# First norm's weight and bias on VectorE, two blocks of the last norm in the down stage, x loaded earlier

## What was changed

The eight products and sums of `aff1` go from GpSimd to VectorE and from the third to the tenth `Fg`/`Fu` pair on (they keep their order). Blocks 0 and 1 of the last norm (`nrm2`, `aff2`, `out`) go from the end of `D` and the start of the merge into the second half of `D`; blocks 2 and 3 stay in the merge. The weight and bias rows of the last norm get places of their own, in `QA` and `VI`, and the bias row no longer lies in `hT`. The row of `g1` is loaded at merge group 0 and not 12, and the rows of x at groups 10, 13, 17 and 20 and not 14, 17, 20 and 23. The units of `pace` see `aff1` with a cost. The load of `ln1w` inside the merge falls away after the first tile, as that row stays in its slot.

```diff
--- before.py
+++ after.py
@@ -55,7 +55,7 @@
         "O": (1.73, 0.0, 1.9), "T1": (0.44, 0.3, 0.3), "Fg": (1.73, 0.6, 0.6), "Fu": (1.73, 0.0, 0.6), "wbf": (0.8, 0.1, 0.1),
         "QK": (0.32, 1.14, 0.0), "mk": (0.0, 0.0, 0.4), "fin": (0.0, 0.0, 1.1), "yT": (0.25, 0.0, 0.4),
         "rT": (0.22, 0.5, 0.0), "rA": (0.22, 0.0, 0.6), "rK": (0.22, 0.0, 0.65), "rO": (0.45, 0.6, 0.0), "rS": (0.0, 0.0, 1.1),
-        "N2": (0.0, 0.0, 0.6), "N3": (0.25, 0.5, 0.0), "nrm1": (0.0, 1.24, 0.0), "nrm2": (0.0, 1.24, 0.0), "aff2": (0.0, 0.0, 1.25),
+        "N2": (0.0, 0.0, 0.6), "N3": (0.25, 0.5, 0.0), "nrm1": (0.0, 1.24, 0.0), "nrm2": (0.0, 1.24, 0.0), "aff2": (0.0, 0.0, 1.25), "aff1": (0.0, 0.0, 1.25),
         "conv": (0.0, 0.35, 0.15), "e": (0.0, 1.2, 0.7), "scan": (0.0, 0.0, 1.1), "cum": (0.25, 0.0, 0.7)}
 
 
@@ -205,11 +205,9 @@
         m += [(k, i, q, dl) for k in ("BA", "BB") for q in (2, 3) for dl in (0, 1)]
         side = []
         if i:
-            side += [(0, ("aff2", i - 1, 0, 0)), (1, ("nrm2", i - 1, 2)), (1, ("aff2", i - 1, 1, 0)), (2, ("nrm2", i - 1, 3)),
-                     (2, ("aff2", i - 1, 2, 0)), (3, ("aff2", i - 1, 3, 0))]
-            side += [(3 + 2 * s4, u) for s4 in range(4) for u in (("aff2", i - 1, s4, 1), ("out", i - 1, s4))]
-            side += [(12, ("bcl", i, 0, "g1")), (12, ("bcl", i, 1, "ln1w"))]
-            side += [(14 + 3 * s4, ("ldx", i, s4)) for s4 in range(4)]
+            side += [(0, ("bcl", i, 0, "g1")), (0, ("nrm2", i - 1, 2)), (1, ("aff2", i - 1, 2, 0)), (1, ("nrm2", i - 1, 3)),
+                     (2, ("aff2", i - 1, 2, 1)), (2, ("out", i - 1, 2)), (4, ("aff2", i - 1, 3, 0)), (5, ("aff2", i - 1, 3, 1)), (5, ("out", i - 1, 3))]
+            side += [(p, ("ldx", i, s4)) for s4, p in enumerate((10, 13, 17, 20))]
         if not last:
             side += [(1 + kc, ("ldxT", i + 1, kc)) for kc in range(8)]
             side += [(23, ("conv", i + 1, kc)) for kc in range(8)]
@@ -257,13 +255,14 @@
             L += rf[:k]
             f = rf[k:]
         for k, s4 in enumerate(range(4)):
-            z = 2 + 2 * k + (8 if i == 0 else 0)
+            z = 9 + 2 * k + (2 if i == 0 else 0)
             f.insert(f.index(("Fg", i, z)), ("aff1", i, s4, 0))
             f.insert(f.index(("Fu", i, z)), ("aff1", i, s4, 1))
         if i == 0:
             f = spread(f, [[(k, p)] for p in range(20, 24) for k in ("ada", "adb")], 8, 36)
-        f.insert(f.index(("Fg", i, 17)), ("bcl", i, 0, "g2"))
-        f.insert(f.index(("Fg", i, 17)), ("bcl", i, 1, "ln2w"))
+        f.insert(f.index(("Fg", i, 19)), ("bcl", i, 0, "g2"))
+        f.insert(f.index(("Fg", i, 18)), ("bcl", i, 3, "ln2w"))
+        f.insert(f.index(("Fg", i, 19)), ("bcl", i, 2, "ln2b"))
         d = []
         for nh in range(1 if last else 2):
             for r in ((0, 1), (2, 3)):
@@ -271,7 +270,6 @@
                 d += [("D", i, nh, g, s4) for s4 in r for g in (4, 5)]
         if last:
 
-            d.insert(2, ("bcl", i, 2, "ln2b"))
             for s4 in range(4):
                 d += [("D", i, 1, g, s4) for g in range(5)]
                 if s4:
@@ -279,9 +277,10 @@
                 d.append(("D", i, 1, 5, s4))
             L += f + d + [("nrm2", i, 3), ("aff2", i, 3, 0), ("aff2", i, 3, 1), ("out", i, 3)]
             break
-        d.insert(d.index(("D", i, 1, 5, 2)), ("nrm2", i, 0))
-        d.insert(d.index(("D", i, 1, 5, 3)), ("nrm2", i, 1))
-        d.append(("bcl", i, 0, "ln2b"))
+        k = d.index(("D", i, 1, 0, 2))
+        late = {3: [("nrm2", i, 0)], 5: [("aff2", i, 0, 0)], 6: [("aff2", i, 0, 1), ("out", i, 0), ("nrm2", i, 1)],
+                8: [("aff2", i, 1, 0)], 9: [("aff2", i, 1, 1), ("out", i, 1)]}
+        d = d[:k] + [x for n, u in enumerate(d[k:]) for x in late.get(n, []) + [u]]
         ahead = f + d
     return L
 
@@ -466,8 +465,8 @@
     slot_free = [[] for _ in range(NSLOT)]
     stage_free = [[] for _ in range(NSTG)]
     pt_free = [[] for _ in range(8)]
-    bc_free = [[], [], []]
-    bc_in = [None, None, None]
+    bc_free = [[], [], [], []]
+    bc_in = [None, None, None, None]
     pv = [None, None]
     dbank = [None] * 4
     last_cast = []
@@ -546,7 +545,8 @@
             T["x", i, s4] = tick("x%d" % s4, 16)
         elif k == "bcl":
             i, slot, what = a
-            u.free = bc_free[slot] if slot < 2 else [T["GBlast", i]]
+
+            u.free = bc_free[slot] + ([T["rO", min(i + 1, NTI - 1), 3]] if slot > 1 else [])
             bc_free[slot] = []
             if what in ("g1", "g2"):
                 u.free = u.free + [("mr%d_%d" % (what == "g2", r), 16) for r in range(4)]
@@ -593,7 +593,7 @@
                 u.war = T.get(("PVlast", i - 1))
                 u.done = tick("a_copy")
             elif kind == "I":
-                u.war = T.get(("rO", i - 1, 3))
+                u.war = [T.get(("rO", i - 1, 3)), T.get(("aff2", i - 2, 3, 0))]
                 u.done = tick("a_copy")
             else:
                 u.war = T.get(("BBlast", i - 1))
@@ -794,16 +794,15 @@
             T["T1pe", i] = u.pe
         elif k in ("aff1", "aff2"):
             i, s4, part = a
-            u.pool = k == "aff1"
-            slot = 1 - part
-            if k == "aff2" and i == NTI - 1 and part:
-                slot = 2
+            u.pool = False
+            slot = 1 - part if k == "aff1" else 3 - part
             u.bc = bc_in[slot]
             u.slot = slot
             u.wait = T[k, i, s4] if part else (T["T1pe", i] if k == "aff1" else T["nrm2", i, s4])
-            u.done = tick("p_aff" if u.pool else "v_xaff")
+            u.done = tick("v_xaff")
             bc_free[slot] = [x for x in bc_free[slot] if x[0] != u.done[0]] + [u.done]
             T[k, i, s4] = u.done
+            T[k, i, s4, part] = u.done
         elif k == "out":
             i, s4 = a
             u.wait = T["aff2", i, s4]
@@ -1016,13 +1015,14 @@
     YB = v2(PT.bitcast(F32)[:])
     YB = [YB[:, h * 512:(h + 1) * 512] for h in range(4)]
     Gf = v2(G.bitcast(F32)[:])
-    hTf = v2(hT.bitcast(F32)[:])[:, 0:D]
+    QAf = v2(QA.bitcast(F32)[:])
+    VIf = v2(VI.bitcast(F32)[:])
 
     def block(t):
         return TMP[:, t, :] if t < NTMP else FB[:, t - NTMP, :]
 
     def bcv(slot):
-        return bc[:, slot, :] if slot < 2 else hTf
+        return bc[:, slot, :] if slot < 2 else QAf if slot == 2 else VIf
 
     def xst(kc):
         return FB[:, 3, :] if kc == 7 else Gf[:, 2048 + kc * 512:2048 + (kc + 1) * 512]
@@ -1279,7 +1279,7 @@
                     act.wait_ge(u.war, *u.stage)
                     e.copy(out=KT[:, i % NT, n, :], in_=ps[u.b][:, :]).then_inc(sem(u.done), 1)
                 elif kind == "I":
-                    act.wait_ge(u.war)
+                    act.wait_ge(*u.war)
                     e.copy(out=VI[:, n, :], in_=ps[u.b][:, :]).then_inc(sem(u.done), 1)
                 elif kind == "G":
                     act.wait_ge(T["KA", i, n])
@@ -1515,7 +1515,7 @@
                 dve.wait_ge(u.pe, u.war, T["mod2"])
                 e.tensor_scalar(out=h2T[:, kc, :], in0=ps[u.b][:, :], scalar1=mod2[:, s, kc:kc + 1], scalar2=mod2[:, s, 8 + kc:9 + kc],
                                 op0=ALU.mult, op1=ALU.add).then_inc(sem(u.done), 1)
-            elif k == "aff2" and not u.pool:
+            elif k in ("aff1", "aff2"):
                 i, s4, part = a
                 dve.wait_ge(u.bc, u.wait)
                 e.tensor_tensor(out=xres[:, s4, :], in0=xres[:, s4, :], in1=bcv(u.slot), op=ALU.add if part else ALU.mult).then_inc(sem(u.done), 1)
@@ -1611,10 +1611,6 @@
                 e.tensor_tensor(out=r1, in0=r1, in1=mhalf[:, 0:1], op=ALU.pow).then_inc(sem(u.r[1]), 1)
                 pool.wait_ge(u.r[1])
                 e.tensor_scalar(out=nmr[:, s4:s4 + 1], in0=mv[:, s4, 0:1], scalar1=r1, scalar2=-1.0, op0=ALU.mult, op1=ALU.mult).then_inc(sem(u.r[2]), 1)
-            elif k in ("aff1", "aff2") and u.pool:
-                i, s4, part = a
-                pool.wait_ge(u.bc, u.wait)
-                e.tensor_tensor(out=xres[:, s4, :], in0=xres[:, s4, :], in1=bcv(u.slot), op=ALU.add if part else ALU.mult).then_inc(sem(u.done), 1)
             elif k == "out":
                 i, s4 = a
                 s, t = divmod(i, NT)
```

## What the kernel has to compute

```python
x = layer_norm(ALPHA * x + (1.0 + g1) * (merged @ w_out[l]), ln1_w[l], ln1_b[l])
h = x * (1.0 + sc2) + sh2
ffn = (jax.nn.silu(h @ w_ffn_gate[l]) * (h @ w_ffn_up[l])) @ w_ffn_down[l]
x = layer_norm(ALPHA * x + (1.0 + g2) * ffn, ln2_w[l], ln2_b[l])
```

## Where the time went without the edit

| what | us |
|---|---|
| median of 3 runs | 4559.34 |
| lowest and highest | 4558.56, 4562.61 |
| the profiled execution, own time | 4575.56 |
| its span, slowest core (6) | 4574.0 |
| spans of the 8 cores | 4546.1 to 4574.0 |
| PE busy | 4380.9 (96%) |
| ACT busy | 2457.0 (54%) |
| DVE busy | 2194.4 (48%) |
| POOL busy | 837.2 (18%) |

### Its profile

One profiled execution on the slowest core, in us unless ns is written; L12 is line 12 of the kernel. 1 busy time (PEld: TensorE's weight loads), 2 busy tenths in 40 slices (PEclk: granted clock), 3 DMA queues, 4 the chain that ended last, 5 costly groups with the idle time before them and its releaser, 6 DMA issues.

```text
span 4574.0 us, 88867 instructions; the slowest of 8 cores (4546.1 to 4574.0 us)
## 1 busy us (share of the span) xinstructions
PE 4380.9 (96%) x30236; PEld 2083.0 (46%) x30236; DVE 2194.4 (48%) x4002; ACT 2457.0 (54%) x4084; POOL 837.2 (18%) x959
## 2 busy tenths in 40 slices
PE   7798999999999999999999999999999999999987
PEld 3343444444444444444444444444444444444443
DVE  4364644545354453542646454453635436254254
ACT  4344453554656657578424345355465674857831
POOL 1021121302012030130121213030211302113020
PEclk8899999999999999999999999999999999999999
DMA  9989746355373553633646463644636346363253
GB/s 312 297 296 323 244 127 202 133 153 181 125 209 107 156 165 100 205 114 102 217 145 213 138 208 125 199 152 128 214 112 207 116 129 203 103 194 119 94 180 129
DMA packets 212131, 786.29 MB, mean 172 GB/s; under 512 B 24122, under 2 KB 24242, under 8 KB 200436
## 3 DMA queue, kind: packets, MB, share of 16 engines
q1 hardware_dynamic: 201716, 746.72, 51.6%
q0 software_dynamic: 9984, 33.89, 2.0%
HBM read 713.40 MB, written 67.13 MB: 171 GB/s over the span
## 4 chain that ended last, share of the span: by engine, by line
PE 86%; DMA 6%; ACT 2%; issue 2%; DVE 2%; SPq 1%; POOL 0%; DVEq 0%; ACTq 0%; POOLq 0%
PE ps L1201 25%; PE ps L1210 13%; PE ps L1055 13%; PE ps L1113 9%; PE ps L1110 7%; PE ps L1233 7%; PE ps L1220 6%; PE ps L1177 3%; DMA ring<-wts_s 3%; DMA V<-wts 2%; ACT PT L1344 1%; PE ps L1192 1%; DMA wts_s<-ring 1%; SPq L1650 0%; DMA y<-xres 0%
## 5 line engine op out<-in xcount | busy, mean ns | idle before, releaser
L1344 ACT ACTIVATE PT<-ps,nb 128x512 bf16<-128x512 f32 (+3 forms) x2304 | 1314.2, 655 | 443.5 <-PE ps L1220 439.4
L1201 PE MATMUL ps<-h2T,ring 128*128 128x512 bf16 x5632 | 1292.7, 381 | 20.1 <-ACT ring L1260 11.8
L1201 PEld LDWEIGHTS ps<-h2T,ring 128*128 128x128 bf16 x5632 | 525.9, 98 | 605.3 <-issue 40.1
L1210 PE MATMUL ps<-ring,G 128*128 128x512 bf16 x2816 | 648.6, 380 | 3.7 <-ACT ring L1260 3.2
L1524 DVE SCALAR_TENSOR_TENSOR TMP<-TMP,ps 128x512 f32<-128x512 f32 x352 | 242.1, 688 | 754.1 <-ACT TMP L1336 753.9
L1113 PE MATMUL ps<-hT,ring 128*128 128x512 bf16 x2048 | 480.5, 383 | 12.4 <-DVE TMP L1504 6.2
L1609 POOL TENSOR_SCALAR rstd<-mv 128x1 f32<-128x1 f32 x128 | 61.1, 477 | 2208.1 <-DVE mv L1511 2208.1
L1055 PE MATMUL ps<-hT,ring 128*128 128x512 bf16 x2048 | 456.9, 381 | 1.3 <-ACT ring L1260 1.2
L1233 PEld LDWEIGHTS ps<-V,PT 128*128 128x128 bf16 x8448 | 291.7, 97 | 231.5 <-issue 230.2
L1504 DVE TENSOR_TENSOR TMP<-ps,bc 128x512 f32<-128x512 f32 x256 | 174.6, 682 | 460.2 <-PE ps L1210 338.8
L1210 PEld LDWEIGHTS ps<-ring,G 128*128 128x128 bf16 x2816 | 260.6, 98 | 284.3 <-issue 7.8
(11 more groups left out here) (168 smaller groups left out, 4062.0 us busy)
## 6 DMA issues: line engine op xcount, KB each, us to landing
ring<-wts_s SPq DMA_DIRECT2D x960, 512.0 KB, 4.5
KT<-wts SPq DMA_DIRECT2D x32, 1024.0 KB, 20.3
V<-wts SPq DMA_DIRECT2D x32, 1024.0 KB, 20.9
wts_s<-ring SPq DMA_DIRECT2D x64, 512.0 KB, 20.9
xres<-x SPq DMA_DIRECT2D x64, 512.0 KB, 18.5
y<-xres POOLq DMA_DIRECT2D x64, 512.0 KB, 9.9
G<-xT SPq DMA_DIRECT2D x112, 256.0 KB, 9.7
bc<-modrow SPq DMA_DIRECT2D x32, 512.0 KB, 10.1
```

Of the source, the lines that this page charges most:

```text
L1201: last = e.matmul(ps[u.b][:, :], lhsT=w[:, kc, (fc % 2) * 128:(fc % 2 + 1) * 128], rhs=h2T[:, kc, :], start=kc == 0, stop=kc == 7)
L1210: last = e.matmul(ps[u.b][:, :], lhsT=G[:, fc, s4 * 128:(s4 + 1) * 128], rhs=w[:, fc - 4 * g, :], start=fc == 0, stop=fc == 21)
L1344: e.activation(out=PT[:, sl + x, q0:512], in_=ps[b][:, q0:512], func=AF.Exp, bias=nb[:, kt, 2 * hp + x:2 * hp + x + 1]).then_inc(sem(u.e[x ...
```

## On the chip

Change in run time: +0.8%.

The kernel after takes 4597.28 us, against 4559.35 us before (medians): the ratio is 1.008, 95% interval 1.0067 to 1.0094. It is slower by 38 us, where 10 us less were forecast, and lies outside the range of 4532 to 4564. Runs in which the cores of one die showed a lower clock are left out of every comparison of times here, and where the profiled execution of an experiment was such a one, a core of the other die is read.

A forecast was written before the change was run, and what follows sets the result against it. The prediction took TensorE to bound the kernel, with only its idle time to be won. Its terms, 6.5 + 3 + 3 - 2 = 10.5 us, took 4559.3 to about 4549 us, range 4532 to 4564.

The forecast's parts named there:

- every other unit keeps its place: Whole kernel: not written in the prediction, whose sum has no term for new places of the attention.
- TensorE bounds the kernel, only its idle time can be won: Whole kernel: TensorE is busy for 96% of the span and 86% of the chain of waits.
- The first norm's products are neutral by their own length on either engine: First norm: 128 products, 299.7 us on GpSimd, about 156 us on VectorE, neither on the path by its own length.
- Half of the 0.86 us per tile that TensorE lacks beside these products comes back, 6 to 7 us: Stretch with the first norm's products: TensorE busy 19.12 of 20 us, 0.86 less than after; half returns in 15 tiles.
- 3 us of the mask waits, as the merge is less crowded: Start of the merge: two last-norm blocks leave it, winning 3 of the 7.8 us of waits for masks.
- 3 us of the 13.4 us of waits for weights: Projections: stores and rows of x spread over a longer time, winning 3 of 13.4 us of weight waits.
- 2 us of cost for the pieces of 1.2 us between VectorE's releases of banks: VectorE: 1.2 us pieces between bank releases cost some tenths of a microsecond in each of 15 tiles, 2 us.
- 0.2 us for each of the 128 products as the way to the other side, or weight loads pushed back: Bank releases delayed, or weight loads pushed back by earlier x loads: 26 us cost against 12 gain, 4573 us.

## Review

### Why the prediction was wrong

The main cause first. The 38 us did not come from the moved work by itself, but from where the host's pacing rule put the attention once two blocks of the last norm had left the merge, and from how these late pieces meet the moved norm. In tiles 2 and 10 the rule moved 14 of 24 pairs of key blocks out of the gate and up stage, 12 of them into the down stage and 2 into the merge. There the last norm's activations stand ahead of the attention's exponentials and the merge's gates in ScalarE's queue and wait for the statistics: on one core TensorE's waits for the exponentials of line 1344 before the products on them went from 11.6 to 18.9 us, and those for the gates from none to 13.1. With the attention put back behind the products where it stood, and all new work kept, the ratio to the kernel before was 1.0001 (0.998 to 1.0021), and tiles 2 to 14 took 3556 us (before 3557, after 3588). It takes both edits: with the attention late but the last norm's units back, these tiles took 3564 us on a core that had 3554.5 before and 3588 after, so late pieces alone cost 10 of its 33 us and their meeting with the moved norm 24. The step of the prediction that failed is one that stood in it at nothing: that every other unit keeps its place (last point below).

Point by point:

- *TensorE bounds the kernel, only its idle time can be won.* Right, and its mirror was overlooked: with 96% busy, any idle time that a new order adds comes on top in full. TensorE's busy time changed by 5 us in the profiled executions, the time by 38.
- *The first norm's products are neutral by their own length on either engine.* Right as far as it can be seen. VectorE was busy 134 us more, and with the attention in its old places the ratio to the kernel before was 1.0001, and the gate and up stages, in which these products stand, took the same (1393.8 us, before 1393.9, medians of eight cores).
- *Half of the 0.86 us per tile that TensorE lacks beside these products comes back, 6 to 7 us.* Wrong. With the attention in its old places the gate and up stages of 13 tiles took 1393.8 us, and 1393.9 before. The part that had a named wait did come: TensorE's two waits for the recurrence's normalised output (0.9 and 3.1 us, in tiles 8 and 9) were gone on every core. But four waits of 0.93 us for VectorE's products of gate and up came in their place, on every core, in tiles 5, 6, 13 and 14. For the rest, a low busy share beside a piece of work had been taken for its effect.
- *3 us of the mask waits, as the merge is less crowded.* Wrong: 7.8 us before, 7.8 us with the new work and the old places, 9.9 us with the change. The four waits do not stand in the merge at all: on core 4 of the kernel before they are at 606, 862, 2782 and 3040 us, each some 12 us into a gate and up stage.
- *3 us of the 13.4 us of waits for weights.* Cannot be told from chance here. The 13.4 us were those of one core; over all eight, waits for weights from 500 to 4400 us sum to 34 us before and 24 us after, three cores had none before, and the time is that of the slowest core.
- *2 us of cost for the pieces of 1.2 us between VectorE's releases of banks.* About the right size, with the attention in its old places: the four waits of 0.93 us above, and 3.1 us more in the down stages, where two blocks of the last norm now stand.
- *0.2 us for each of the 128 products as the way to the other side, or weight loads pushed back.* Neither: TensorE's waits for VectorE to free the gate's bank went from 7.7 to 10.5 us on most cores, and were 7.7 with the new work and the old places, and the waits for weights did not grow.
- The step that failed is one that the prediction did not take: "moved" was read as if every other unit kept its place. So the prediction gave the new places of the attention no cost. The diff changes the list that `pace` reads and the costs it goes by, and `pace` decides the places of 8 to 64 attention pairs per tile by one limit that jumps (0.60 and not 0.65 in tile 2). What this did was 31 to 33 us in tiles 2 to 14, on the two cores read by stage. The list could have been counted before any run.

What the traces do not settle: of the 38 us, 31 to 33 lie in tiles 2 to 14. The other 5 to 7 us are not placed: the first two tiles and the last together took the same within 2 us in both profiled executions (median of the eight cores), the first two differ by up to 20 us between cores of one kernel, and the time is that of the slowest core. Whether the 10 us of late pieces alone come from the merge or from the down stage was not separated by a run either: with no attention in the merge the tiles took 3559 us, but then fewer pieces stood in the down stage too. The stage times with the norm put back point to the merge: on one core, gate and up fell by 25 us with 24 pairs fewer, the down stages grew by 15 us with 13 pairs more, and the merges by 20 us with 11 pairs more. At the 1.1 us a pair of the first two, the merges are some 8 us too long; that is an estimate. And the 10 us are a reading of traces: by the times of whole runs the kernel with the norm put back was not slower than the kernel before (ratio 0.9978, 0.9947 to 1.0009), while the kernel before with nothing changed but the late attention was (1.004, 1.0015 to 1.0065).

ScalarE takes its work in order: in the trace of the kernel after, the last norm's activation starts at 728.38 us, after 4.52 us of idle time, and the exponentials of scores that were written by 727.76 us come behind it, at 729.53. The Trainium skill, "PSUM — Partial Sum Buffer", section "Engine vs sequencer instructions", states that the queues of ScalarE, VectorE and GpSimd are strict FIFO; the trace agrees. By that rule an early unit is safe only while nothing urgent stands behind it, as in the run with the attention put back, where ScalarE was idle for 25.73 us before the same activation and TensorE ran on without a gap.

### What to carry to other kernels

Where a program weaves one stage's pieces between another's by a cost rule, a small edit to either is an edit to all placements: count the pieces per stage in the old and the new order first, and time the edit once with the old placement held. Moving a unit earlier in a shared order does not make it finish earlier if its input is late; here it made what stood behind it on that engine wait. And moving it later again is no cure by itself: four norm products of 1.22 us set later freed ScalarE, but then held up a division on VectorE, and TensorE waited 3.3 us for it in each of four tiles.

### What the runs showed of the hardware that was not expected

The power of 128 values on GpSimd, a link of the statistics' chain, took 0.57 to 0.58 us in most cases and 1.63 to 1.64 us where VectorE began a 1.22 us product of two SBUF operands just before it (746.45 and 746.47 us). The Trainium skill, "SBUF — State Buffer", section "Who interferes with whom", states that a `tensor_tensor` with both inputs in SBUF contends with GpSimd's reads, and that issue order decides who blocks; the trace agrees, with about 1.05 us of delay for a product of 1.22 us that itself took no longer. The kernel before has the same, beside the last norm's products: 1.33 us where the product had begun 0.31 us earlier. So taking the large products off GpSimd did not part the two engines: small steps that stay on it are held up as before.
